# Filter magnitudes of a long convolution summed on another engine, and a dense segment moved within each step

**Profiler page.** One profiled execution on the slowest core, in us unless ns is written; L12 is line 12 of the kernel. 1 busy time (PEld: TensorE's weight loads), 2 busy tenths in 40 slices (PEclk: granted clock), 3 DMA queues, 4 the chain that ended last, 5 costly groups with the idle time before them and its releaser, 6 DMA issues.

```text
span 4812.1 us, 39586 instructions
## 1 busy us (share of the span) xinstructions
PE 4635.5 (96%) x16572; PEld 2303.9 (48%) x16572; DVE 2067.7 (43%) x2485; ACT 1006.8 (21%) x1349; POOL 3.9 (0%) x7
## 2 busy tenths in 40 slices
PE   7999999999999999999999999999999999999998
PEld 3456666443444444554555554444444444444444
DVE  3555555134333466643444433513643254333412
ACT  3145555111111100001333322322310010000000
POOL 0000000000000000000000000000000000000000
PEclk9999999998999999999999999999999999999999
DMA  6100000222231522221111011112131121111211
GB/s 251 69 26 10 10 7 9 104 79 79 90 105 64 200 103 101 105 93 61 36 39 36 28 35 40 40 44 75 46 131 42 40 105 53 44 44 44 77 44 55
DMA packets 106813, 320.29 MB, mean 67 GB/s; under 512 B 26085, under 2 KB 44261, under 8 KB 99082
## 3 DMA queue, kind: packets, MB, share of 16 engines
q1 hardware_dynamic: 89708, 306.22, 18.0%
q10 hardware_dynamic: 16928, 11.54, 0.7%
HBM read 257.36 MB, written 60.36 MB: 66 GB/s over the span
## 4 chain that ended last, share of the span: by engine, by line
PE 68%; DVE 7%; issue 1%; DMA 1%; ACT 1%; DVEq 0%; SPq 0%; ACTq 0%
PE late_dense L122 31%; PE late_four L3315 10%; PE late_two L3315 5%; PE late_four L3545 3%; PE late_four L1431 3%; PE late_four L2371 2%; PE late_four L1620 2%; PE late_dense L3545 1%; PE late_two L1700 1%; PE late_two L1708 1%; PE late_four L1448 1%; PE late_four L1443 1%; PE late_two L3545 1%; PE late_two L1637 1%; DVE arena L2607 1%
## 5 line engine op out<-in xcount | busy, mean ns | idle before, releaser
L122 PE MATMUL late_dense<-arena 128*128 128x512 f32 x4008 | 1778.9, 601 | 10.1 <-ACT arena L135 7.6
L122 PEld LDWEIGHTS late_dense<-arena 128*128 128x128 f32 x4008 | 765.5, 193 | 950.6 <-issue 944.1
L3315 PE MATMUL late_four<-arena 128*128 128x512 f32 x1160 | 504.5, 592 | 0.0
L135 ACT ACTIVATE arena<-late_dense 128x512 f32<-128x512 f32 x198 | 118.1, 597 | 1172.9 <-PE late_dense L122 1151.4
L3315 PEld LDWEIGHTS late_four<-arena 128*128 128x128 f32 x1160 | 220.4, 190 | 277.4 <-issue 273.8
L122 PE MATMUL attn_dense<-arena 128*128 128x512 f32 x640 | 281.3, 597 | 4.4 <-ACT arena L637 2.1
L3315 PE MATMUL late_two<-arena 128*128 128x512 f32 x576 | 253.4, 592 | 0.0
L3364 DVE TENSOR_TENSOR arena<-late_four,arena 128x512 f32<-128x512 f32 x145 | 98.6, 689 | 298.9 <-PE late_four L3315 294.4
L839 PE MATMUL attn_dense<-matrices,arena 128*128 128x128 f32 x1280 | 188.3, 283 | 17.5 <-ACT arena L885 15.8
L122 PEld LDWEIGHTS attn_dense<-arena 128*128 128x128 f32 x640 | 121.0, 191 | 158.9 <-issue 153.2
L1431 PE MATMUL late_four<-arena 128*128 128x512 f32 x384 | 169.7, 595 | 9.3 <-DVE arena L1465 3.2
(11 more groups left out here) (389 smaller groups left out, 4672.7 us busy)
## 6 DMA issues: line engine op xcount, KB each, us to landing
arena<-in_ada_w SPq DMA_DIRECT2D x12, 2048.0 KB, 7.8
arena<-in_w_ffn_in SPq DMA_DIRECT2D x44, 512.0 KB, 4.1
arena<-in_hy_tables SPq DMA_DIRECT2D x16, 1280.0 KB, 6.1
arena<-in_hy_w_in SPq DMA_DIRECT2D x32, 512.0 KB, 3.3
spectrum<-arena SPq DMA_DIRECT2D x8, 2048.0 KB, 8.4
arena<-spectrum SPq DMA_DIRECT2D x8, 2048.0 KB, 12.8
arena<-in_w_gates SPq DMA_DIRECT2D x32, 512.0 KB, 3.3
spill<-arena SPq DMA_DIRECT2D x26, 512.0 KB, 4.4
```

Source lines behind the costliest of these rows:

```text
L122: mm = pe.matmul(self.ps[:, n % SEG], self.wbuf[:, slot, k], job.rhs[:, k, cols], start=(job.first and k == 0), stop=(job.last and k == kt ...
L135: act.activation(job.out[:, cols], self.ps[:, n % SEG], job.func, scale=job.scale, bias=job.bias).then_inc(self.emptied[n % SEG], 1)
L3315: mm = pe.matmul(product_bank(M, name, i), left[:, k], right[:, k], start=(k == 0), stop=(k == 3))
```

**Starting point.**

| what | measured |
|---|---|
| profiled execution's span | 4812.1 us |
| its time beside the three timed runs | median 4819.48 us |
| TensorE busy, whole span | 4635.5 us (96%) |
| VectorE, ScalarE busy | 2067.7 us (43%), 1006.8 us (21%) |
| GpSimd busy | 3.9 us (7 instructions) |
| filter steps and what follows to the first load of `z`, 1084 to 1635 us | TensorE busy 527.9 of 551 us |
| the same stretch, VectorE and ScalarE | 194.0 and 86.7 us |
| granted TensorE clock, 1084 to 1115 us (taps of the first step) | 0.50 of full speed |
| granted TensorE clock around a step boundary: 1194 to 1199, 1199 to 1204, 1204 to 1208, 1208 to 1215 us | 1.00, 0.61, 0.50, 0.84 |
| TensorE waited for a turned tile's copy ahead of the sum (3 times) | 3.3 us, longest 1.1 |
| TensorE waited for the load of `z` ahead of the first round | 1.4 us |

**Reference program.**

```python
def hyena_filters(L, w1, b1, w2, b2, w3, b3, freq):
    ...
    h = h * jnp.exp(-t * jnp.abs(deltas))[:, None, None, :]
    fwd, bwd = h[:, :, 0], h[:, :, 1]
    kern = jnp.concatenate([fwd, jnp.zeros((1, HY_ORDER, HY_WIDTH), jnp.float32), bwd[:0:-1]], axis=0)
    kern = kern / jnp.sum(jnp.abs(kern), axis=0, keepdims=True)
    return jnp.fft.rfft(kern, axis=0)

def hyena_mixer(h, w_in, conv_w, conv_b, f_w1, f_b1, f_w2, f_b2, f_w3, f_b3, freq, skip, w_out):
    L = h.shape[1]
    p = h @ w_in
    u = short_conv(p[..., :(HY_ORDER + 1) * HY_WIDTH], conv_w, conv_b)
    gate = p[..., (HY_ORDER + 1) * HY_WIDTH:]
    parts = jnp.split(u, HY_ORDER + 1, axis=-1)
    k_f = hyena_filters(L, f_w1, f_b1, f_w2, f_b2, f_w3, f_b3, freq)
    z = parts[0]
    for o in range(HY_ORDER):
        z = parts[o + 1] * long_conv(z, k_f[:, o], skip[o])
    return (z * jax.nn.silu(gate)) @ w_out
```

**Patch.** In each step GpSimd adds magnitude tiles 1 to 7 into tile 0 as they come, and one product with the column of ones sums that tile. The even products follow directly, class 2 first, and only class 0 waits for the mended row; the product that turns the total into a column comes behind them. Of the dense segments one moves from between the odd and the even products of a step to the step's end; the first step takes in two more, behind its tap tiles 1 and 7, and two segments behind the fourth step go away. The short convolutions, their turns, the weight loads and the evictions are put in the new order. Lines of the semaphores' making and the call of the new GpSimd function are left out below.

```diff
@@ -1400,32 +1400,34 @@
         uses = []
         for it in range(STEPS):
             uses += [("first", it)]
-            uses += [("t", 4 * it - 3), ("t", 4 * it - 2)] if it else []
+            uses += [("t", 4 * it - 2)] if it else []
             uses += [("total", it), ("scale", it)]
             uses += [("t", 4 * it - 1)] if it else []
-            uses += [("t", 4 * it)]
-        uses += [("t", 13), ("t", 14), ("t", 15)]
+            uses += [("t", 4 * it), ("t", 4 * it + 1)]
+        uses += [("t", 14), ("t", 15)]
         self.use = {key: n for n, key in enumerate(uses)}
 
     def ring_row(self, name):
         return self.ring[:, self.ring_use[name] % 2]
 
 
-def even_pe(pe, Y, s, first, second):
+def even_pe(pe, Y, s, first, second, fixed=0):
 
 
     if s:
         pe.wait_ge(Y.x_ready, s)
-    pair_pe(pe, Y, s, 0, first, second)
-
-
-def pair_pe(pe, Y, s, odd, first, second):
+    pair_pe(pe, Y, s, 0, first, second, fixed)
+
+
+def pair_pe(pe, Y, s, odd, first, second, fixed=0):
 
 
 
     if s:
         pe.wait_ge(Y.table_in, 16 * s)
-    for a, r in enumerate((odd, odd + 2)):
+    for a, r in ((1, odd + 2), (0, odd)):
+        if fixed and a == 0:
+            pe.wait_ge(Y.row_fixed, fixed)
         for part, rhs in enumerate((first, second)):
             for k in range(2):
                 mm = pe.matmul(Y.group[:, 2 * a + part], Y.table[:, r, part, k], rhs[:, 2 * r + k], start=(k == 0),
...
@@ -1495,7 +1497,6 @@
     sp.dma_start(Y.skip, A["hy_skip"][0:1, 0:BANK]).then_inc(Y.skip_in, 16)
     for it in range(STEPS):
         if it:
-            dense.load(sp, 4 * it + 1)
             dense.load(sp, 4 * it + 2)
         if it == 1:
             sp.wait_ge(Y.taps_filled, 16)
...
@@ -1505,12 +1506,13 @@
             o, half = divmod(it + 1, 2)
             sp.wait_ge(Y.row_fixed, it + 1)
             sp.dma_start(Y.skip, A["hy_skip"][o:o + 1, half * BANK:(half + 1) * BANK]).then_inc(Y.skip_in, 16)
+        dense.load(sp, 4 * it + 3)
         table(2 * it + 1)
-        dense.load(sp, 4 * it + 3)
         store_spectrum(2 * it)
         dense.load(sp, 4 * it + 4)
         table(2 * it + 2)
         store_spectrum(2 * it + 1)
+        dense.load(sp, 4 * it + 5)
     sp.wait_ge(Y.row_fixed, STEPS)
     sp.dma_start(Y.back.rearrange("p f r s m -> p (f r s m)"), A["hy_back_tables"]).then_inc(Y.back_in, 16)
     sp.wait_ge(Y.x_stored, 16 * 2 * STEPS)
...
@@ -1518,7 +1520,7 @@
         sp.wait_ge(Y.turned_out[s], 16 * 4)
     sp.dma_start(Y.z[0], A["turned"][0].rearrange("q p (h c) -> h p q c", h=2)[0]).then_inc(Y.z_in, 16)
     sp.dma_start(Y.z[1], A["turned"][0].rearrange("q p (h c) -> h p q c", h=2)[1]).then_inc(Y.z_in, 16)
-    at = 4 * STEPS + 1
+    at = 4 * STEPS + 2
     for j, (o, half) in enumerate(ROUNDS):
         for f in range(2):
             if j:
...
@@ -1530,8 +1532,7 @@
             load_last(sp, Y, half, range(2))
         if j == 0:
             dense.load(sp, at)
-            dense.load(sp, at + 1)
-            at += 2
+            at += 1
         table(2 * STEPS + 2 * j + 1)
         dense.load(sp, at)
         dense.load(sp, at + 1)
...
@@ -1625,36 +1626,36 @@
                     pe.wait_ge(Y.aux_read, Y.use["first", it])
                 pe.matmul(aux[0:1, 0:BANK], Y.hid[:, 0:1], Y.w3[:, 0, cols], start=True,
                           stop=True).then_inc(Y.aux_filled, 1)
-            if it and q % 2:
+            if q == LT - 1:
+                if it == 0:
+                    pe.wait_ge(Y.shifted, DT)
+                dense.multiply(pe, 1)
+            elif q == 1 or it and q % 2:
                 dense.multiply(pe, 1)
             if it and q == 3:
-                turn_pe(pe, Y, 4 * it - 3)
-        if it:
-            turn_pe(pe, Y, 4 * it - 2)
+                turn_pe(pe, Y, 4 * it - 2)
         pe.wait_ge(Y.aux_read, Y.use["total", it])
-        for q in range(LT):
-            pe.wait_ge(Y.magnitudes, 8 * it + q + 1)
-            mm = pe.matmul(aux[0:1, BANK:L], Y.ones[:, 0:1], Y.mag[:, q], start=(q == 0), stop=(q == LT - 1))
-        mm.then_inc(Y.aux_filled, 1)
+        pe.wait_ge(Y.summed, (LT - 1) * (it + 1))
+        pe.matmul(aux[0:1, BANK:L], Y.ones[:, 0:1], Y.mag[:, 0], start=True, stop=True).then_inc(Y.aux_filled, 1)
+        even_pe(pe, Y, 2 * it, Y.plus, Y.minus, it + 1)
         pe.wait_ge(Y.aux_read, Y.use["scale", it])
         for c in range(4):
             mm = pe.matmul(aux[:, c:c + 1], Y.total[:, c * P:(c + 1) * P], Y.ones[0:1, 0:1], start=True, stop=True)
         mm.then_inc(Y.aux_filled, 1)
-        pe.wait_ge(Y.row_fixed, it + 1)
-        even_pe(pe, Y, 2 * it, Y.plus, Y.minus)
-        if it == 0:
-            pe.wait_ge(Y.shifted, DT)
         dense.multiply(pe, 1)
+        if it:
+            turn_pe(pe, Y, 4 * it - 1)
         odd_lags_pe(pe, Y, 2 * it)
         if it:
-            turn_pe(pe, Y, 4 * it - 1)
-        dense.multiply(pe, 2)
+            turn_pe(pe, Y, 4 * it)
+        dense.multiply(pe, 1)
+        if it == 0:
+            turn_pe(pe, Y, 0)
         even_pe(pe, Y, 2 * it + 1, Y.plus, Y.minus)
         dense.multiply(pe, 1)
         odd_lags_pe(pe, Y, 2 * it + 1)
-        turn_pe(pe, Y, 4 * it)
-    dense.multiply(pe, 2)
-    turn_pe(pe, Y, 13)
+        turn_pe(pe, Y, 4 * it + 1)
+        dense.multiply(pe, 1)
     dense.multiply(pe, 2)
     turn_pe(pe, Y, 14)
 
...
@@ -1731,15 +1732,13 @@
             act.activation(Y.S[:, q], Y.minus[:, q], ACT.Abs).then_inc(Y.absolute, 1)
             if it == 0 and 3 <= q < 7:
                 for m in (2 * (q - 3), 2 * (q - 3) + 1):
-                    act.wait_ge(Y.scaled, m + 1)
+                    act.wait_ge(Y.scaled, m + 2)
                     act.activation(Y.later[:, m], Y.later[:, m], ACT.Identity,
                                    bias=Y.mod[:, 3 * DT + m, 0:1]).then_inc(Y.shifted, 1)
-            if it and q % 2:
+            if q == 1 or q == LT - 1 or it and q % 2:
                 evict(act, 1)
             if it and q == 3:
-                turn_act(act, Y, 4 * it - 3)
-        if it:
-            turn_act(act, Y, 4 * it - 2)
+                turn_act(act, Y, 4 * it - 2)
         act.wait_ge(Y.aux_filled, Y.use["total", it] + 1)
         if it:
             act.wait_ge(Y.row_fixed, it)
...
@@ -1749,12 +1748,14 @@
         evict(act, 1)
         if it:
             turn_act(act, Y, 4 * it - 1)
-        evict(act, 2)
+            turn_act(act, Y, 4 * it)
+        evict(act, 1)
+        if it == 0:
+            turn_act(act, Y, 0)
         group_act(act, Y, 2 * it + 1, 4 * it + 3)
         evict(act, 1)
-        turn_act(act, Y, 4 * it)
-    evict(act, 2)
-    turn_act(act, Y, 13)
+        turn_act(act, Y, 4 * it + 1)
+        evict(act, 1)
     evict(act, 2)
     turn_act(act, Y, 14)
     for j in range(4):
...
@@ -1829,18 +1830,18 @@
             if q >= 2:
                 largest(it, q - 2)
             if it == 0 and q == 1:
-                dve.reciprocal(Y.later_mean, Y.later_mean).then_inc(Y.inverted, 1)
+                dve.reciprocal(Y.later_mean, Y.later_mean).then_inc(Y.scaled, 1)
             if it == 0 and 2 <= q < 6:
-                dve.wait_ge(Y.inverted, 1)
+                dve.wait_ge(Y.scaled, 1)
                 for m in (2 * (q - 2), 2 * (q - 2) + 1):
                     dve.scalar_tensor_tensor(Y.later[:, m], Y.later[:, m], Y.one_plus[:, 1, 0, m:m + 1], Y.later_mean, ALU.mult,
                                              ALU.mult).then_inc(Y.scaled, 1)
-            if it and q == 4:
+            if it and q == 2:
                 conv(4 * it - 2)
+            if it and q == 5:
+                conv(4 * it - 1)
         largest(it, LT - 2)
         largest(it, LT - 1)
-        if it:
-            conv(4 * it - 1)
         dve.wait_ge(Y.aux_read, Y.use["total", it] + 1)
         dve.wait_ge(Y.skip_in, 16 * (it + 1))
         dve.tensor_tensor(Y.skip, Y.skip, Y.total, ALU.mult).then_inc(Y.scale_step, 1)
...
@@ -1858,15 +1859,15 @@
         for f in range(2):
             s = 2 * it + f
             group_dve(dve, Y, s, 0)
-            if f:
-                conv(4 * it + 1)
+            if not f:
+                conv(4 * it)
             if s:
                 dve.wait_ge(Y.x_stored, 16 * s)
             dve.wait_ge(Y.group_filled, 2 * s + 2)
             dve.wait_ge(Y.group_read, s + 1)
             spectrum_dve(dve, Y, group[:, 0:2], group[:, 3:1:-1])
             if not f:
-                conv(4 * it)
+                conv(4 * it + 1)
     conv(14)
     conv(15)
     for j, (o, half) in enumerate(ROUNDS):
...
@@ -2300,6 +2301,17 @@
 
     sp.wait_ge(M.summed_up, 7 * (GATE_PAIRS + m // 2 + 1))
     sp.dma_start(M.A["x3"][:, m], M.x[:, m]).then_inc(M.x3_stored, 16)
+
+
+def hyena_pool(pool, Y):
+
+    sums = LT - 1
+    for it in range(STEPS):
+        for q in range(1, LT):
+            pool.wait_ge(Y.magnitudes, LT * it + q + 1)
+            if q > 1:
+                pool.wait_ge(Y.summed, sums * it + q - 1)
```

(8 more changed lines are left out.)

**Forecast.** TensorE was taken to set the pace of the filter steps, busy 527.9 of 551 us. The terms 24 + 8 + 3 + 14 + 15 - 7 - 13 give 44 us, taken as 41: 4778 us, range 4764 to 4795.

**Outcome.** The edit saved 1.1% of the run time.

The changed kernel takes 4761.11 us in the median of four runs (4757.08 to 4769.98), the kernel before beside it 4817.44 us (four runs, 4809.51 to 4824.1). The ratio is 0.9887 with a 95% interval of 0.9871 to 0.9904: 56 us less. The profiled execution's span is 4759.7 us.

The account below looks back on a forecast made before the run.

Parts of the forecast that it names:

- The sum's records: Sum of magnitudes: eight products (16 records, 7.04 us) become one, about 6 us less in each of four steps, 24 us.
- The hole behind the sum: TensorE's idle time while ScalarE and VectorE mend the skip row; even products cover it, 2 us a step, 8 us.
- The wait for a turned tile's copy ahead of the sum: Transposed tile's wait of 1.1 us before the magnitudes are summed, in three steps: 3 us saved.
- Waits at the boundaries: Three step boundaries where TensorE waits 6.1 to 7.7 us for VectorE; a 6.87 us dense segment there saves 13.8 us.
- the clock behind them: After the step-boundary waits the clock fell to 0.5; avoiding this saves some 5 us each time, 15 us.
- A rival reading: First-boundary records: VectorE's tap reads pace them, so moving dense segments alone gains about 14 us; no chance given.
- The price: Costs charged against the gain: 7 us in the first step, 13 at the end, and small new waits on tables.
- 7 us for the first step: Two dense segments (13.7 us) taken in at half the clock cost 7 us more than they save later.
- 13 for the end: Behind the fourth step, one segment less: the wait grows from 1.4 to 9 us, a clock drop costs 5 more.
- 3 for waits on tables: Small new waits on tables, place not given, for which the gain was taken as 41 us instead of 44.
- Slower if an addition takes about 8 us: GpSimd additions that slow, or slowing VectorE, make seven outlast the 50 us of tile arrivals: about 4835 us; chance slower 0.03.

**Why the forecast had the causes right and the gain too small.**

The main cause of the measured gain is that TensorE, which sets the pace of these steps, lost 26.3 us of products, and with them waits and the slow records behind the waits. Two parts carry it. Moving one dense segment of each step to the step's end, alone, took the kernel from 4815.54 to 4789.56 us (26.0 us). Summing the magnitudes on GpSimd with the even products straight behind the one product, alone, took it from 4814.25 to 4791.01 us (23.2 us). Together that is 49.2 of the measured 56.3 us. In the profiled executions, from the first tap product to the first round, the two save 27.6 and 20.1 us of 51.8. The remaining 4 us were not isolated; the two segments added to the first step hide an 8.0 us wait for GpSimd that the second of these runs still had.

The forecast was 4778 us, 41 us below, in a range of 4764 to 4795; 4761.11 us lies 3 us under it. The interval of the measured ratio puts the median between 4755 and 4771 us, so those 3 us are within the noise; the sum of the terms nevertheless came out too small. The forecast also put all of TensorE's waits in these steps down to VectorE; of 22.7 us, 6.0 were waits for ScalarE and 1.4 the wait for the load of `z`. Point by point:

- **The sum's records, forecast 24 us:** right, 26.3 us. But the forecast took them to count in full by themselves, and that is wrong. With the sum alone moved to GpSimd the kernel gained 6.4 us: the even products behind the shortened sum took up to 10.06 us instead of 7.13 at a fallen clock, 8.5 us in all, and GpSimd was waited for 8.0 us in the first step. With the even products put straight behind the one product as well, and nothing else, the gain was 23.2 us. So the records were worth their time because the changed kernel also puts other work where the waits were.
- **The hole behind the sum, forecast 8 us:** mis-sized. The waits were 4.2 us; the product that turns the total into a column, about 1 us a step, had stood in that hole and now stands on the path behind the even products (4.19 us before, 3.91 after).
- **The wait for a turned tile's copy ahead of the sum, forecast 3 us:** right, 3.3 us went; 1.0 us of waits for GpSimd came in its place.
- **Waits at the boundaries, forecast 14 us, and the clock behind them, 15 us:** right. The 13.8 us of waits are gone; behind them the tap and first-row products lost 12.4 us and the dense segments 4.5, 16.9 together. With the moved segment alone the ten records behind the first boundary took 4.58 us at a granted clock of 1.00, not 8.2 us at 0.61 and 0.50. A rival reading, that VectorE paces these records, would have left them slow.
- **The price, forecast 23 us:** this is the term that failed: 7 us for the first step, 13 for the end, 3 for waits on tables. Measured are about 5, 9 and none. The first step's even products start 8.6 us later with 13.7 us of dense work taken in, while 8.0 us of products and a 2.1 us hole went: 8.6 + 8.0 + 2.1 - 13.7 is 5.0. Its reason failed too: the forecast charged the two segments for running at half the clock. They took 3.9 us more than at full clock, but the first of them raised the clock, and the step's tap products took 5.8 us less. What the first step paid was 6.9 us of new waits for VectorE and ScalarE. With GpSimd's additions held back until VectorE's scalings of the later columns were done, the step up to the even products was 2.8 us shorter, so the additions cause part of these waits. At the end the wait for the load of `z` grew from 1.4 to 8.1 us, where the forecast had 9, but the clock cost 1.9 us (the first pair took 9.00 us, not 7.13) and not 5. No wait for a table arose in the four steps. That is 9 us too much charged.
- **Slower if an addition takes about 8 us:** it takes 1.26 to 1.77 us, and in steps 2 to 4 of the changed kernel TensorE waits for GpSimd 0.3 us each. It is close: the last addition ends just after the dense segment over it does.

Up to the first round the trace gives 51.8 us, and of the distance between that and 41 the overcharged price is the largest part. The way from there to 56.3 us lies outside the filter steps. The rounds give 4.7 us back: 1.9 in that first pair, and 2.8 in the products that turn the spectra back (117.3 us before, 120.1 after), for which the forecast had no term. Behind the rounds the profiled execution is 5 us faster in stages that the change does not touch, and the traces of the six experiments differ there by as much. The last 4 us lie between the medians (56.3 us apart) and the two profiled executions (52.4 us apart).

**What to carry to other kernels.**

Before products are taken off the busiest engine, look at what stands on both sides of them: when short work between two waits goes, the records behind it may slow down, and the change may gain little (6.4 us here) until other work is put into the wait (23.2 us). Work that is needed anyway and depends on nothing near is worth most at the point where an engine must wait, and its gain is the wait plus the slow records that would have followed. A clock drop priced at one place need not cost the same at another: behind the first boundary's wait of 3.8 us the records up to the end of the next dense segment lost 5.3 us, behind the 8.1 us wait for the load of `z` the first pair lost 1.9. And work put into a stretch at the low clock can raise the clock for what follows it, so its price is not simply its own time at half speed.

**What the runs showed of the hardware.**

The clock of TensorE fell behind groups of short waits, not only behind one long wait, but not every time. With the sum alone on GpSimd, holes of 1.11, 0.68 and 0.31 us around about 1 us products were followed in the third step by a stretch at 0.74 on the mean, part of it at the lower and part at the higher of the levels of 1.2 and 2.4 GHz, and the even products took 9.86 us; in the second step, behind holes of 1.11, 0.68 and 0.72 us, they took 7.13. Eight products between the holes did not settle it either: in the kernel before the even products took 7.13 us in all four steps, but with only the dense segments moved, and the holes 1.11, 0.68 and 0.38 us as before, they took 8.83 us in two of them. Why the clock falls in one step and not in the other stays open. With the even products straight behind the one product they took 7.06 us in all four steps of the changed kernel.

The Trainium skill ("TensorE: Matmul & The Clock Gate", section "HAM oscillation — how this bites in real kernels") describes loops in which each pass begins at the low clock because the products are shorter than the wait for the next data. The trace agrees with it in part only: at the three step boundaries the clock fell to 0.50 behind waits of 3.8, 6.1 and 3.9 us, but some 70 us of products without a wait stood ahead of each.

VectorE and GpSimd held each other up, but not in every instruction. Beside GpSimd's additions VectorE's scaling with two inputs in SBUF took up to 1766 ns instead of 746, and the additions 1.72 us instead of 1.27; VectorE's products of a tap tile in PSUM with the decay stayed at 0.69 us. With the additions held back until the scalings were done, all eight took 744 to 747 ns. The Trainium skill ("SBUF — State Buffer", section "Who interferes with whom") says that a VectorE instruction with two SBUF inputs contends with a GpSimd instruction that reads SBUF, and that one with at most one SBUF input, outside the two-port modes, does not; the trace agrees, with these numbers.
